# Issuing the transfers of x from ScalarE beside a SyncE queue of weights in a hybrid attention layer

## The diff under test

The six transfers of x leave SyncE's list and go to ScalarE, which issues them in the same order ahead of all its other work. SyncE issues the four key tiles one after the other, and waits for the transfer of x chunks 4 and 5 before it issues the first wide tile and all that follows.

```diff
+KEY_TILES = 4
...
-            def load_x(i):
-                first, end = X_PIECES[i]
-                cols = slice(NC + S * first if first else 0, NC + S * end)
-                sp.dma_start(xin[:, cols], xt[:, cols]).then_inc(x_load[i], 16)
-
-            load_x(0)
             for k in range(len(TILES)):
+                if k == KEY_TILES:
+                    sp.wait_ge(x_load[4], 16)
                 load_weights(k)
-                if k == 0:
-                    load_x(1)
-                    load_x(2)
-                    load_x(3)
-                if k in (1, 2):
-                    load_x(k + 3)
-
                 if k == 4:
...
         @block.scalar
         def _(act):
             A = nc.scalar
+            for i, (first, end) in enumerate(X_PIECES):
+                cols = slice(NC + S * first if first else 0, NC + S * end)
+                act.dma_start(xin[:, cols], xt[:, cols]).then_inc(x_load[i], 16)
             act.wait_ge(zeroed, 1)
```

## The program it belongs to

```python
h = rmsnorm(x, pre_norm_g[layer])
proj = h @ w_in[layer]                 # 1024 x 3864, cut into the head groups
(q_a, k_cmp, v_cmp, k_slc, v_slc, k_win, v_win, gate_a, z_a, q_b, k_b, v_b, z_b) = parts
kc = compress_blocks(apply_rope(kv(k_cmp), cos, sin), ...)   # MLP over blocks of 32 keys
vc = compress_blocks(kv(v_cmp), ...)
o_cmp, o_slc = nsa_compressed_and_selected(qa, kc, vc, ...)
o_win, _ = banded_attention(qa, ..., SWA_WINDOW - 1)
o_a = g[0] * o_cmp + g[1] * o_slc + g[2] * o_win
o_b = dilated_mixture(rope(q_b), rope(k_b), v_b)
mixed = concatenate([o_a * silu(z_a), o_b * silu(z_b)])
x = x + rmsnorm(mixed @ w_out[layer], post_norm_g[layer])
```

## Where the time went without the edit

| what | value |
|---|---|
| time, median of three runs | 154.34 us |
| the profiled execution: its own time, span of its slowest core | 155.99 us, 153.8 us |
| spans of the cores | 148.6 to 153.8 us, slowest core 1 |
| TensorE busy on core 1 | 138.9 us, 90% of the span |
| VectorE, ScalarE busy on core 1 | 83.6 us, 67.2 us |
| moved over the whole span | 28.08 MB, 183 GB/s |
| matmuls from 6 to 15 us | 25 on core 1, 40 on cores 0 and 2, 25 to 34 on the others |
| granted clock from 15 to 20 us | 0.67 on core 1, 0.66 on core 7, 1.00 on the others |
| TensorE busy from 20 to 60 us on core 1 | 38.38 us of 40 |

### One profiled run, no edit

One profiled execution on the slowest core, in us unless ns is written; L12 is line 12 of the kernel. 1 busy time (PEld: TensorE's weight loads), 2 busy tenths in 40 slices (PEclk: granted clock), 3 DMA queues, 4 the chain that ended last, 5 costly groups with the idle time before them and its releaser, 6 DMA issues.

```text
span 153.8 us, 2192 instructions; the slowest of 8 cores (148.6 to 153.8 us)
## 1 busy us (share of the span) xinstructions
PE 138.9 (90%) x828; PEld 107.7 (70%) x828; DVE 83.6 (54%) x212; ACT 67.2 (44%) x131; POOL 1.7 (1%) x11
## 2 busy tenths in 40 slices
PE   7654999999995999999999999999999999999820
PEld 7644999839655686887657487877899888849400
DVE  0337796487204630416189646574969669533182
ACT  3429791671125402227071823536735463550160
POOL 4000000000000000000000000000000000000000
PEclk9999699999999999999999999999999999999996
DMA  4968999979869578686484470751850400040003
GB/s 87 162 252 296 331 332 285 322 199 311 298 210 370 212 279 276 230 305 225 192 237 173 131 253 30 229 180 56 300 193 2 136 0 4 0 128 9 0 0 68
DMA packets 9401, 28.08 MB, mean 183 GB/s; under 512 B 1456, under 2 KB 2224, under 8 KB 9392
## 3 DMA queue, kind: packets, MB, share of 16 engines
q1 hardware_dynamic: 9392, 27.95, 55.9%
HBM read 27.69 MB, written 0.26 MB: 182 GB/s over the span
## 4 chain that ended last, share of the span: by engine, by line
PE 76%; DMA 12%; ACT 3%; SPq 3%; DVE 2%; issue 1%; DVEq 0%
PE ps L932 17%; PE ps L888 17%; PE ps L889 15%; PE ps L890 15%; DMA raw<-in_w_narrow 12%; PE ps L1003 2%; PE ps L980 2%; PE ps L969 2%; ACT w_h L342 1%; SPq L285 1%; PE ps L1007 1%; PE ps L1038 1%; ACT L424 1%; PE ps L1044 1%; PE ps L1059 1%
## 5 line engine op out<-in xcount | busy, mean ns | idle before, releaser
L888 PE MATMUL ps<-w_h,x_h 128*128 128x384 f32 (+1 forms) x112 | 43.4, 387 | 4.8 <-DVE w_l L563 2.0
L889 PE MATMUL ps<-w_h,x_l 128*128 128x384 f32 (+1 forms) x112 | 41.1, 367 | 0.0
L890 PE MATMUL ps<-w_l,x_h 128*128 128x384 f32 (+1 forms) x112 | 41.0, 366 | 0.0
L888 PEld LDWEIGHTS ps<-w_h,x_h 128*128 128x128 f32 x112 | 21.6, 193 | 11.3 <-issue 5.9
L890 PEld LDWEIGHTS ps<-w_l,x_h 128*128 128x128 f32 x112 | 21.7, 194 | 2.0
L889 PEld LDWEIGHTS ps<-w_h,x_l 128*128 128x128 f32 x112 | 21.7, 194 | 1.4
L563 DVE TENSOR_TENSOR w_l<-raw,w_h 128x1024 fp32r<-128x1024 f32 (+2 forms) x16 | 17.0, 1065 | 8.8 <-ACT w_h L342 8.7
L342 ACT ACTIVATE w_h<-raw 128x1024 fp32r<-128x1024 f32 (+2 forms) x16 | 14.9, 932 | 8.7 <-DMA raw<-in_w_narrow 8.7
L932 PE MATMUL ps<-raw,xs 128*64 128x512 f32 x64 | 15.7, 606 | 0.0
L658 DVE SCALAR_TENSOR_TENSOR x_l<-xin,x_h 128x512 fp32r<-128x512 f32 x8 | 5.7, 750 | 8.6 <-ACT x_h L409 8.5
L359 ACT ACTIVATE pt_h<-ps 128x512 fp32r<-128x512 f32 x8 | 4.8, 598 | 12.4 <-PE ps L1003 12.4
(11 more groups left out here) (185 smaller groups left out, 204.7 us busy)
## 6 DMA issues: line engine op xcount, KB each, us to landing
raw<-in_w_wide SPq DMA_DIRECT2D x40, 512.0 KB, 6.1
raw<-in_w_narrow SPq DMA_DIRECT2D x7, 384.0 KB, 9.5
xin<-in_xt SPq DMA_DIRECT2D x2, 512.0 KB, 10.3
xin<-in_xt SPq DMA_DIRECT2D x3, 256.0 KB, 8.6
cst<-in_consts SPq DMA_DIRECT2D x1, 480.0 KB, 7.9
raw<-in_w_narrow SPq DMA_DIRECT2D x2, 192.0 KB, 4.4
xin<-in_xt SPq DMA_DIRECT2D x1, 260.0 KB, 3.6
gpost<-in_post_g SPq DMA_DIRECT2D x1, 256.0 KB, 3.9
```

The lines of the kernel that those rows point to most:

```text
L888: T.matmul(dst, r32(lh), r32(rh_), start=first, stop=False)
L889: T.matmul(dst, r32(ll), r32(rh_), start=False, stop=False)
L890: return T.matmul(dst, r32(lh), r32(rl), start=False, stop=last)
```

## On the chip

Change in run time: +1.2%.

The change makes the kernel slower by 1.2%: the ratio to the kernel before is 1.0116, with a 95% interval of 1.0081 to 1.0151. On the 154.34 us of before that is 156.1 us. The ratio leaves out the executions that ran slow, 9 of the 20 of the kernel after, eight of them at 158.4 to 160.1 us; the medians of all are 157.5 us after and 154.7 before. The execution of the profile took 156.59 us; its slowest core is core 5, with a span of 154.8 us.

What follows compares the result with a forecast made beforehand. The prediction took core 1, the slowest, to be bound by arriving data up to its second key panel. The kernel's 154.34 us plus 1.4 us for that panel's later start gave 155.7 us, range 152.6 to 158.4.

Steps and rivals of the forecast that it cites:

- The second panel's start would hang on x chunk 3: Second key panel: ScalarE casts x chunks 0 to 3 before splitting tile 1, so the start waits for chunk 3, 1028 KB deep.
- An even share of the engines: Start of second key panel: with equal bytes per queue, 2056 KB move first, TensorE starts near 16.1 us, 1.4 us later.
- packets in turn: Start of second key panel: alternating packets let nearly all four key tiles pass first, 2564 KB by 13.6 us, 2.9 us later.
- The longer idle keeps the slow matmuls and may bring them to more cores: Matmuls after TensorE's idle before the second key panel: they stay at 0.52 us against 0.34, perhaps on cores that had none.
- What moves at the second panel reaches the end: From second key panel to end: TensorE hardly waits again, 90% busy, so the shift, 1.4 us, should reach the end.
- It is the second panel's start that counts: Second key panel on core 1: its start at 14.68 us, after 1.99 us idle, was taken as what shifts the end.
- ScalarE's issuing would be mostly hidden: ScalarE's start: six issues at 0.46 us each bring its first cast near 5.0 instead of 4.36; that 0.6 us mostly hidden.
- Holding the wide tiles back would cost little: Transfers behind the key tiles: holding the wide tiles back costs little, since they are used much later; no size given.
- The rival, a second queue that fills the slow stretch: Transfers, 5 to 9 us: some 250 GB/s, start 0.5 us earlier, slow matmuls gone (1.6 us), 152.2 us; faster by over 1%: 0.24.

## Review

### Why the time came out near the forecast

The forecast was 155.7 us, with a range of 152.6 to 158.4 and slower by over 1% as its likeliest class. The kernel takes 1.0116 times as long as before, 156.1 us on the 154.34 of before.

**The main cause: chunk 3 of x arrives later, because key tiles share the engines with it, and ScalarE's fixed list stalls on it.** Before, one queue delivered x and the key tiles in the order in which they are used. With x in a queue of its own, the four key tiles are all issued beside it within 3.7 us (core 5) and share the DMA engines from the start, though two of them are not needed yet. Chunk 3 then landed at 14.0 us instead of 10.6 (means of the cores, as all times here unless a core is named). ScalarE works through a fixed list in which tile 1 stands behind chunk 3, and the later chunks and tiles behind that. Its cast of tile 1 moved from 11.88 us to 14.69. On the slowest core it then worked on without a wait, so that the cast of the last pair of x chunks moved from 17.43 to 19.32, although that pair had landed no later than before (17.3 us against 17.4); TensorE's first value panel (the matmuls with the first tile behind the keys) moved from 32.58 to 34.56. With nothing altered but the order of the one queue, so that x stood behind the key tiles, chunk 3 landed at 14.4 us, tile 1 was cast at 15.05, the last x at 19.64, and the kernel took 1.0277 (1.0229 to 1.0325) of the time before. A late chunk 3 and what follows from it are enough for the whole loss and more. The other two suspects are not: with ScalarE alone kept busy until 6.5 us, as late as in the changed kernel, the ratio was 0.9991 (0.9950 to 1.0031), and with the wide tiles (the weights behind the four key tiles) held back until x chunks 4-5 had landed it was 1.0001 (0.9946 to 1.0055).

Point by point:

- *The second panel's start would hang on x chunk 3.* Right. In the changed kernel ScalarE waits 3.60 us for that chunk on the slowest core and casts tile 1 directly behind it. With tiles 2 and 3 held until chunk 3 had landed, the chunk landed at 11.8 us and the cast of tile 1 went back from 14.69 to 12.46. (On core 1 of before chunk 3 was cast at 11.80 us; the forecast, reading a row that begins with chunk 2, took it to be there from 11.17.)
- *An even share of the engines would make that start 1.4 us later, packets in turn 2.9 us.* The even share was the likeliest case, and this term was too small. The mean start of the second panel (TensorE's matmuls with tile 1) moved by 2.8 us (14.05 to 16.85). The Trainium skill, page "DMA: Bandwidth & Descriptors", section "Queues, rings and completion order", says that each DMA engine takes turns between the queues that have work for it, a packet at a time. By that rule the weights, whose rows are 3 KB against 2 KB of x, get ahead if their packets are the larger, and the trace agrees: on core 5, from 8 to 10 us, the two queues moved 157 and 156 packets, 0.43 MB of weights and 0.29 MB of x. But most of the lateness there is not the share. The sum took a piece to be ready for its reader 1.4 us after the bytes up to its end had been moved. On core 5 the 2056 KB of the even share had been moved before 10 us, and the queue of x alone had moved the 1.05 MB of chunks 0 to 3 before 11 us; chunk 3 was cast at 14.57, when that queue had moved 1.82 MB. Later pieces of x were moved while a part of chunk 3 was still missing. Why is not shown. That 2.9 us is near the 2.8 measured is thus partly luck.
- *The longer idle keeps the slow matmuls and may bring them to more cores.* Wrong for the second panel. On two cores of the kernel before (one of them the slowest, core 1) matmuls of 0.52 us instead of 0.34 had made that panel 1.5 us longer, at a granted clock of 0.67 and 0.66 from 15 to 20 us. In the changed kernel no core has them there; on six cores they fall in the first panel, behind which TensorE had to wait anyway. On core 1, for which the forecast was worked out, the second panel starts 2.1 us later and the first value panel only 0.6 us.
- *What moves at the second panel reaches the end.* Not in full. Of the 2.8 us, 2.4 were left at the fourth key panel and 2.0 at the first value panel; the time grew by 1.8 us (1.16% of 154.34). The first 0.4 us is the slow matmuls just named. The next 0.4 us is the stretch from the fourth key panel to the first value panel, 9.80 us before and 9.39 after. Inside it TensorE needs the sums of squares of x from VectorE. Before, it waited 0.47 us for them on two cores, and on one of these (core 2) a clock of 0.66 followed from 25 to 30 us and made the stretch 2.3 us longer than on most others; in the changed kernel TensorE comes later than the sums, and no core waits. From the first value panel on nothing more is lost: from there to the end of the span it is 118.9 us in both kernels (means of the cores, spans 151.5 and 153.5 us). A loss of 2.8 us sized at 1.4, and 1.0 us given back that the sum did not have, is why the total of 1.4 came so close to 1.8: the two errors offset each other, which is luck.
- *It is the second panel's start that counts.* This step failed. With tile 1 split ahead of chunk 3 the second panel started 1.2 us earlier than in the changed kernel, and the time stayed at 1.0146 (1.0072 to 1.0220) of before. On five cores TensorE then waited 0.3 to 0.5 us for the sums of squares, and two of them lost more to a lower clock (0.79 and 0.73 from 30 to 36 us). Those sums stand at the end of ScalarE's list, and its casts of the last chunks had come only 0.25 us earlier. In the ten kernels measured (before, changed and eight variants of the two) the time goes with these casts: where the last pair was cast at 16.3 to 17.4 us it stayed within 0.2% of before, at 18.8 to 19.3 us it was 1.2 to 1.5% above, and at 19.6 to 20.3 us 2.4 to 2.8%. The second panel's start sorts them into the same three groups (13.5 to 15.0, 15.5 to 16.9, 17.3 to 17.9 us), so the order alone does not decide between the two, and no run moved the last pair alone; against the second panel speaks that in two kernels it started 1.2 and 1.3 us earlier than in the changed one, and a gain of as much (0.8%) lies outside both measured intervals.
- *ScalarE's issuing would be mostly hidden.* Right in effect, though its size was too small: the six issues took 4.23 us on the slowest core instead of 2.8, so the first cast came at 7.18 us instead of 5.0, and the first panel at 9.21. With ScalarE alone kept as late the slowest core took no longer, and the mean span of the cores grew by 0.5 us.
- *Holding the wide tiles back would cost little.* Right for the single queue, 1.0001. In the changed kernel it leaves a hole in the transfers: 4.35 MB had been moved by 20 us, against 4.81 before (means). The changed kernel without its wait was not tried, but its trace leaves little room for a loss there: all eight cores take 9.39 us from the fourth key panel to the first value panel, as short as the shortest of before, and the 118.9 us behind it are unchanged.
- *The rival, a second queue that fills the slow stretch.* The stretch was filled: 181 to 403 GB/s from 5 to 9 us on the slowest core, against 60 to 123 on the slowest before. But it was filled in good part with weights that were not due. By 10 us 1.87 MB had been moved on average, instead of 1.68, and the chunk of x that everything waited for was later all the same.

One thing stays open. In the changed kernel itself no run brought the time back. Holding tiles 2 and 3 until chunk 3 was there let chunk 3 land at 11.8 us, but ScalarE then waited 1.5 us for tile 2, which came late in its turn. The trace has the first value panel 0.9 us earlier than in the changed kernel; the measured ratio, 1.0132 (1.0067 to 1.0196), cannot tell that from nothing.

### What to carry to other kernels

Splitting loads over two queues does not only add a queue; it gives up the order between them. If one queue already delivers in the order of use, a second lets what is not yet due compete with what is, and a consumer that works through a fixed list then stalls on the slower stream (here 3.60 us on the slowest core). Holding one item back only moves the stall to that item if the list comes to it soon. The Trainium skill, page "DMA: Bandwidth & Descriptors", section "Issuing engines are not separate DMA queues", says that starting transfers from several engines saves only the time to start them; here the traces agree: tile 1 landed 1.3 us earlier than before (10.5 us for 11.9) and lay waiting for chunk 3 of x, which landed 3.4 us later. When a change moves a start, look also at the next thing that the late stream feeds (here the sums of squares): an earlier start of one panel was mostly lost there.

### What the runs showed of the hardware that was not expected

- Six issues on ScalarE took 3.4 to 6.3 us, depending on the core, while SyncE beside it issued four transfers (half of tile 0 and tiles 1 to 3) in 2.1 to 3.4 us. Before, SyncE alone had taken 1.38 us for three issues of x. The automatic table load (1.28 us) comes only behind the issues, at 4.99 us on the slowest core instead of 0.74.
- Two queues with work moved their packets one for one (157 and 156 from 8 to 10 us on core 5), so the one with the larger packets moved more bytes, 0.43 MB against 0.29.
- A transfer can land long after its queue has moved as many bytes as lie up to its end: chunk 3 of x, 1.05 MB deep in its queue, landed at 14.6 us on core 5, when the queue had moved 1.82 MB.
- A wait of TensorE of 0.47 us for the sums of squares was followed by a lower clock on some cores: 0.79 and 0.73 on average from 30 to 36 us on two cores of the kernel with tile 1 split first, 0.66 from 25 to 30 us on one of the kernel before. On other cores with the same wait the clock stayed at 1.00.
- The same slow matmuls (0.52 us instead of 0.34) cost about 1.5 us when they fell in the second key panel, and next to nothing when they fell in the first, ahead of a wait.
